# Second attention: one key projection for both key heads and a copy across partitions; two norms and the last updates re-ordered

**Profiler page.** One profiled execution on the slowest core, in us unless ns is written; L12 is line 12 of the kernel. 1 busy time (PEld: TensorE's weight loads), 2 busy tenths in 40 slices (PEclk: granted clock), 3 DMA queues, 4 the chain that ended last, 5 costly groups with the idle time before them and its releaser, 6 DMA issues.

```text
span 1953.9 us, 31066 instructions; the slowest of 8 cores (1945.7 to 1953.9 us)
## 1 busy us (share of the span) xinstructions
PE 1829.5 (94%) x10240; PEld 829.9 (42%) x10240; DVE 1201.8 (62%) x1723; ACT 643.1 (33%) x944; POOL 158.9 (8%) x180
## 2 busy tenths in 40 slices
PE   2899999999999998998887999999999999999996
PEld 1334444444444443444333444444444444444442
DVE  1376666666667834665775434356776666666677
ACT  2552111111114645773787222234611111111144
POOL 1000000000000000126542000000000000000000
PEclk9899999999999998999998999999999999999998
DMA  9943324333112553331220411071021111111114
GB/s 186 224 87 51 67 46 70 62 55 55 34 33 98 143 106 77 58 80 39 68 66 17 104 32 33 17 194 44 1 55 33 23 23 32 33 33 33 33 44 172
DMA packets 20711, 129.88 MB, mean 66 GB/s; under 512 B 2384, under 2 KB 3152, under 8 KB 11344
## 3 DMA queue, kind: packets, MB, share of 16 engines
q0 software_dynamic: 12672, 74.89, 22.7%
q1 hardware_dynamic: 7888, 53.02, 7.5%
HBM read 179.19 MB, written 23.59 MB: 104 GB/s over the span
## 4 chain that ended last, share of the span: by engine, by line
PE 84%; DVE 4%; DMA 4%; issue 4%; ACT 3%; POOL 1%; another core or an unknown queue 0%; DVEq 0%; ACTq 0%; POOLq 0%; SPq 0%
PE ps L578 38%; PE ps L535 20%; PE ps L594 19%; PE ps L723 2%; DMA ada<-w_ada 2%; PE ps L681 2%; PE ps L564 2%; DVE tmpn L1012 1%; ACT sqb L849 1%; DMA nv_na<-vst 1%; DMA wslot<-f1w 1%; POOL ropet L1139 1%; DMA wslot<-f2w 1%; DVE xT L950 1%; PE ps L552 1%
## 5 line engine op out<-in xcount | busy, mean ns | idle before, releaser
L578 PE MATMUL ps<-hT,wslot 128*128 128x512 bf16 x3520 | 839.4, 381 | 17.1 <-ACT hT L810 14.6
L950 DVE SCALAR_TENSOR_TENSOR xT<-ps,scal,xT 128x512 f32<-128x512 f32 x880 | 620.6, 744 | 217.9 <-PE ps L594 217.0
L578 PEld LDWEIGHTS ps<-hT,wslot 128*128 128x128 bf16 x3520 | 346.0, 98 | 441.3 <-issue 32.0
L594 PE MATMUL ps<-actb,wslot 128*128 128x512 bf16 x1760 | 456.1, 381 | 10.6 <-DVE xT L950 6.3
L820 ACT ACTIVATE sgb<-ps 128x512 f32<-128x512 f32 x220 | 130.9, 595 | 803.7 <-PE ps L578 803.4
L594 PEld LDWEIGHTS ps<-actb,wslot 128*128 128x128 bf16 x1760 | 169.7, 98 | 222.2 <-issue 24.2
L939 DVE TENSOR_TENSOR actb<-ps,sgb 128x512 bf16<-128x512 f32 x220 | 152.1, 691 | 161.6 <-PE ps L578 158.2
L535 PE MATMUL ps<-hT,w_g 128*128 128x512 bf16 x640 | 144.7, 379 | 0.0
L1033 DVE TENSOR_TENSOR tmpn<-ps,tmpn 128x512 f32<-128x512 f32 x80 | 55.3, 692 | 121.6 <-PE ps L535 121.6
L846 ACT ACTIVATE sqb<-tmpn 128x1024 bf16<-128x1024 f32 (+4 forms) x104 | 96.9, 948 | 74.5 <-DVE tmpn L1012 59.9
L810 ACT ACTIVATE hT<-tmpn,scal 128x512 bf16<-128x512 f32 x120 | 84.1, 720 | 87.8 <-DVE tmpn L927 87.2
(11 more groups left out here) (97 smaller groups left out, 1128.7 us busy)
## 6 DMA issues: line engine op xcount, KB each, us to landing
adas<-w_ada POOLq DMA_DIRECT2D x17, 1024.0 KB, 11.2
wslot<-f1w POOLq DMA_DIRECT2D x11, 1024.0 KB, 9.4
wslot<-f2w POOLq DMA_DIRECT2D x11, 1024.0 KB, 7.9
xT<-x_fm SPq DMA_DIRECT2D x5, 2048.0 KB, 17.9
scrX<-xT SPq DMA_DIRECT2D x5, 2048.0 KB, 7.7
xT<-scrX SPq DMA_DIRECT2D x5, 2048.0 KB, 12.5
y_fm<-xT SPq DMA_DIRECT2D x10, 1024.0 KB, 3.9
csT<-c_cs SPq DMA_DIRECT2D x16, 512.0 KB, 3.5
```

The lines of the kernel that those rows point to most:

```text
L578: mm = e.matmul(banks[u.b], wv[:, c, j * 128:(j + 1) * 128], hT[:, c, tsl(t)], start=(c == 0), stop=(c == 7))
L594: mm = e.matmul(banks[u.b], wdv[:, j, dc * 128:(dc + 1) * 128], actb[k % 3][:, j, :], start=(j == 0), stop=(j == G - 1))
L950: e.scalar_tensor_tensor(xT[:, HOME[t], dc, :], banks[u.b], scal[:, ph, 2, dc, kind(t):kind(t) + 1], xT[:, HOME[t], dc, :], ALU.mult, ALU. ...
```

**Timings so far.**

- median of 3 executions: 1958.69 us (1955.33 to 1966.05)
- the profiled execution: 1955.41 us, span 1953.9 us
- spans of the eight cores: 1945.7 to 1953.9 us
- TensorE busy: 1829.5 us (94%)
- VectorE busy: 1201.8 us (62%)
- ScalarE busy: 643.1 us (33%)
- GpSimd busy: 158.9 us (8%)

**Reference program.**

```
x = x + 0.5 * gt1 * swiglu(modulate(x, norm_ffn1, sh1, sc1), f1_gate, f1_up, f1_down)
y, aux = mixer(modulate(x, norm_mix, shm, scm))
x = x + gtm * y
x = x + 0.5 * gt2 * swiglu(modulate(x, norm_ffn2, sh2, sc2), f2_gate, f2_up, f2_down)
...
y_swa = swa_latent(axial_rope(qb), axial_rope(kb), vb, ck_swa, cv_swa, swa_sink)   # mixer B, latent
...
y_sample = rmsnorm(x, norm_final)
```

**Modification.** The keys of both key heads are projected together, 128 columns at once: key head 0 lands on partitions 0 to 63 and key head 1 on 64 to 127. The projections of keys for attention B are 5 instead of 10 and rotations ahead of it 8 instead of 12. For each tile two DMAs copy the halves to the other partitions of a second buffer, and the first pair of heads waits for them. In the first feed-forward the squares of tiles 3 and 4 are taken at other steps, and their norms are applied over two steps instead of one. In the second feed-forward the final scaling of tile 3 no longer alternates with the last eight updates but stands behind the squares of tile 4. The output of tile 4 is stored in four pieces instead of two.

```diff
-    wk_sw = din("wk_sw", [128, 2048])
+    wk_sw = din("wk_sw", [128, 1024])
...
-    SQ = {0: {(0, 1): (0, 2), (0, 2): (0, 3), (0, 3): (0, 4), (10, 1): (1, 0), (10, 2): (1, 1), (10, 3): (1, 2)},
+    SQ = {0: {(0, 1): (0, 2), (1, 1): (0, 3), (1, 2): (0, 4), (10, 1): (1, 0), (10, 2): (1, 1), (10, 3): (1, 2)},
...
-    NM = {0: {(1, 1): (0, 2), (1, 2): (0, 3), (1, 3): (0, 4), (9, 3): (1, 0, 0), (10, 2): (1, 0, 4), (9, 4): (1, 1, 0),
+    NM = {0: {(1, 1): (0, 2), (0, 2): (0, 3, 0), (1, 2): (0, 3, 4), (0, 3): (0, 4, 0), (1, 3): (0, 4, 4), (9, 3): (1, 0, 0), (10, 2): (1, 0, 4), (9, 4): (1, 1, 0),
...
             down(ph, *pend[0], dc)
-            if ph == 2:
-                scale(3, 3, range(dc, dc + 1))
...
-                fillers([("ks", 0, t), ("ks", 1, t)])
-                fillers([("qs", 0, t)])
+                fillers([("ks", 0, t), ("qs", 0, t)])
...
     squares(3, 4)
+    scale(3, 3)
     norm(3, 4)
     scale(3, 4)
...
-        return n // 3 if n < 12 else n - 8
+        return n // 2 if n < 8 else n - 4
...
+        def pair_keys(s, at0, n):
+
+            if s.br == 0:
+                return [kn[s.c % 2][:, at0:at0 + n]] * 2
+            return [ks[:, (s.c // 2 + hh) % 2, at0:at0 + n] for hh in range(2)]
...
+                            if s.c == 0:
+                                for t in (0, 1) if s.t == 0 else (min(s.t + 1, 3),) if s.t < 4 else (4,):
+                                    e.wait_ge(d_dup[t], 32)
...
-                            mm = e.matmul(ps[:, s.slot + hh, off:off + n], kk[lo], qq[lo], start=(i == 0), stop=True,
+                            mm = e.matmul(ps[:, s.slot + hh, off:off + n], kk[hh][lo], qq[lo], start=(i == 0), stop=True,
...
+            def change_over(t):
+
+                for lo, hi in ((0, 64), (64, 0)):
+                    e.dma_start(out=ks[hi:hi + 64, 1, tsl(t)], in_=ks[lo:lo + 64, 0, tsl(t)]).then_inc(d_dup[t], 16)
+
             store(("vs", 0, 4))
             for n in range(len(ropes)):
-                if n == 12:
-                    for kv in range(2):
-                        store(("ks", kv, 4))
+                if n == 8:
+                    store(("ks", 0, 4))
+                    change_over(4)
+                if ropes[n][0] == "ks":
+                    e.wait_ge(r_done, n + 1)
+                    change_over(ropes[n][2])
...
             for t in range(NT):
-                for h in range(2):
-                    e.wait_ge(fin_norm, 8 * t + 4 * h + 4)
+                k = 4 if t < 4 else 2
+                for c in range(0, NCH, k):
+                    e.wait_ge(fin_norm, 8 * t + c + k)
```

More of the change, by code:

```diff
@@ L134, in build @@
     nv_na = dout("nv_na", [4, 128, 512])
-    nk_sw = dout("nk_sw", [2, 64, 512])
+    nk_sw = dout("nk_sw", [128, 512])
     nv_sw = dout("nv_sw", [512, 128])
@@ L189, in build @@
     stores["vs", 0, 4] = len(stores)
-    for kv in range(2):
-        stores["ks", kv, 4] = len(stores)
+    stores["ks", 0, 4] = len(stores)
     FIRST = [(g, t) for t in range(NT) for g in range(2)]
@@ L383, in build @@
         d_kv = [sem(f"d_kv{i}") for i in range(2)]
+        d_dup = [sem(f"d_dup{i}") for i in range(NT)]
         d_y = sem("d_y")
@@ L436, in build @@
         w_qs = put("w_qs", [128, NCH, 512], BF16, W0 + 4096)
-        w_ks = put("w_ks", [128, NCH, 256], BF16, W0 + 12288)
+        w_ks = put("w_ks", [128, NCH, 128], BF16, W0 + 12288)
         w_vs = put("w_vs", [128, NCH, 128], BF16, W0 + 16384)
@@ L653, in pe @@
                                 e.wait_ge(r_done, rope_no["qs", s.c, s.t] + 1)
-                                e.wait_ge(r_done, rope_no["ks", s.c // 2, min(s.t + 1, 3)] + 1)
+                                e.wait_ge(r_done, rope_no["ks", 0, min(s.t + 1, 3)] + 1)
                             else:
-                                for u in (u_pj["qs", s.c, 4], u_pj["ks", s.c // 2, 4]):
+                                for u in (u_pj["qs", s.c, 4], u_pj["ks", 0, 4]):
                                     e.wait_ge(ps_free[u.b], u.done)
+                            if s.c == 0:
+                                for t in (0, 1) if s.t == 0 else (min(s.t + 1, 3),) if s.t < 4 else (4,):
+                                    e.wait_ge(d_dup[t], 32)
                     q = (qn if s.br == 0 else qs)[s.c % 2]
@@ L661, in pe @@
                         kk = ckn[:, s.c, s.m * 128:(s.m + 1) * 128] if s.br == 0 else cks[:, s.c // 2, s.m * 128:(s.m + 1) * 128]
-                        todo.append((0, TILE, kk, q[:, tsl(s.t)]))
+                        todo.append((0, TILE, [kk, kk], q[:, tsl(s.t)]))
                     elif s.kind == "pr":
@@ L665, in pe @@
                             k0 = TS + i * 256 + s.m * 128
-                            kk = kn[s.c % 2][:, k0:k0 + 128] if s.br == 0 else ks[:, s.c // 2, k0:k0 + 128]
-                            todo.append((i * 256, 256, kk, q[:, TS + i * 256:TS + (i + 1) * 256]))
+                            todo.append((i * 256, 256, pair_keys(s, k0, 128), q[:, TS + i * 256:TS + (i + 1) * 256]))
                     elif s.kind == "na":
@@ L670, in pe @@
                             k0 = s.g * TILE + b * 128
-                            todo.append((off, n, kn[s.c % 2][:, k0:k0 + 128], grid(q[:, tsl(s.t)])[:, rows, cols]))
+                            todo.append((off, n, pair_keys(s, k0, 128), grid(q[:, tsl(s.t)])[:, rows, cols]))
                     else:
@@ L675, in pe @@
                             n = 128 * (n1 - n0 + 1)
-                            todo.append((off, n, ks[:, s.c // 2, mb * 128:(mb + 1) * 128], q[:, n0 * 128:(n1 + 1) * 128]))
+                            todo.append((off, n, pair_keys(s, mb * 128, 128), q[:, n0 * 128:(n1 + 1) * 128]))
                             off += n
@@ L757, in store @@
                 e.wait_ge(ps_full[u.b], u.full)
-                lo = slice(0, 64) if key[0] == "ks" else slice(0, 128)
                 if n < 4:
@@ L762, in store @@
                         e.wait_ge(tm_full, 2 * NT * NCH)
-                    buf = vst[n]
+                    buf = vst[n][:]
                 else:
@@ L769, in store @@
                     buf = kvst[n % 2]
-                e.copy(buf[lo, :], banks[u.b][lo, :]).then_inc(ps_free[u.b], 1)
+                e.copy(buf, banks[u.b]).then_inc(ps_free[u.b], 1)
             e.wait_ge(d_prm, 16)
@@ L1178, in store @@
                 else:
-                    dst, src = nk_sw[key[1]], kvst[n % 2][0:64, :]
+                    dst, src = nk_sw, kvst[n % 2]
                 e.dma_start(out=dst, in_=src).then_inc(d_kv[n % 2], 16)
@@ L1213, in sp @@
             for t in range(NT):
-                for h in range(2):
-                    e.wait_ge(fin_norm, 8 * t + 4 * h + 4)
-                    e.dma_start(out=y_fm[t, :, h * 2048:(h + 1) * 2048],
-                                in_=xT[:, HOME[t], 4 * h:4 * h + 4].rearrange("p c n -> p (c n)")).then_inc(d_y, 16)
-            e.wait_ge(d_y, 16 * 2 * NT)
+                k = 4 if t < 4 else 2
+                for c in range(0, NCH, k):
+                    e.wait_ge(fin_norm, 8 * t + c + k)
+                    e.dma_start(out=y_fm[t, :, c * TILE:(c + k) * TILE],
+                                in_=xT[:, HOME[t], c:c + k].rearrange("p c n -> p (c n)")).then_inc(d_y, 16)
+            e.wait_ge(d_y, 16 * (2 * NT + 2))
             for d in d_st:
@@ L1326, in _prep @@
     wqk = [np.concatenate([w[:, i * 128:(i + 1) * 128], w[:, 512 + i * 128:512 + (i + 1) * 128]], axis=1) for i in range(4)]
-    kb = w[:, 2048:2176].reshape(D, 2, 1, 64)
-    wks = np.concatenate([kb, kb], axis=2).reshape(D, 256)
     wbn, wbs = f(w_branch_na)[0], f(w_branch_swa)[0]
@@ L1344, in _prep @@
         "wv_na": tight(rows(w[:, 1024:1536]).reshape(128, 4096)), "wqk_na": tight(np.stack([rows(a).reshape(128, 2048) for a in wqk])),
-        "wq_sw": tight(rows(w[:, 1536:2048]).reshape(128, 4096)), "wk_sw": tight(rows(wks).reshape(128, 2048)),
+        "wq_sw": tight(rows(w[:, 1536:2048]).reshape(128, 4096)), "wk_sw": tight(rows(w[:, 2048:2176]).reshape(128, 1024)),
         "wv_sw": tight(rows(w[:, 2176:2304]).reshape(128, 1024)), "w_mg": tight(np.stack(mg)),
```

**Estimate beforehand.** The prediction took the start of attention B to be bound by the rotary chain, not by TensorE. Its savings, 10.6 + 4 + 2.5 = 17 us, gave 1941 us, range 1934 to 1949.

**Effect.** The edit saved 1.1% of the run time.

The kernel after took 1936.16 us (median of four executions, 1934.74 to 1937.72). Its ratio to the kernel before, timed beside it, is 0.9885 with a 95% interval of 0.9861 to 0.9909, which is 18 to 27 us less; executions in which the cores of one die showed a lower clock and took longer are left out of the ratio and of the medians here. The forecast was 1941 us in a range from 1934 to 1949.

The account below looks back on a forecast made before the run.

Parts of the forecast that it names:

- GpSimd's chain of rotations: Start of attention B: GpSimd's multiplies follow each other 2.65 us apart, so VectorE and then TensorE wait for rotations.
- four rotations less: Start of attention B: twelve rotations become eight, saving 4 x 2.65 = 10.6 us, counted on GpSimd.
- the copy that the first scores need: Start of attention B: issued near 910, about 10 us before scores could start near 920, so it should be hidden.
- The case on the other side: Attention B: second key tile's copies need 32 us, first scores near 942, time about 1963 us; chance of slower 0.03.
- spreading two norms: First feed-forward: scalings of tiles 3 and 4 over two steps each remove most of two wait clusters, 4 us.
- the scalings behind the updates: End of the kernel: eight scalings hide under the statistics and a 2.21 us wait on VectorE, saving 1.5 us.
- the halved last store: End of the kernel: the last store is half as large, saving about 1 us.

**Why the prediction was right, and where its sizes were off.**

**Main cause: a shorter chain of rotations.** The prediction said that GpSimd's chain of rotations bounds the start of attention B, and that four rotations less are worth 4 x 2.65 = 10.6 us. The runs show it. From the first key projection to the first merge matmul the cores took 169.9 us before and 159.7 us after, 10.2 us less, and the first band of scores on VectorE came 11.27 us sooner in the median. On the slowest cores it came 11.1 us sooner; 10.2 us of that lie ahead of the last rotation's multiply on VectorE (33.0 us after the first key projection before, 22.8 us after) and 0.9 us behind it, which the prediction did not count. It is the rotations and not the 40 matmuls that count: with these matmuls put back (8.6 us) and the rotations left out, the first band came only 2.5 us later; with two more adds per key tile on GpSimd and no matmuls put back it came 7.3 us later, near the 3 x 2.49 = 7.5 us of adds that stand ahead of it. The key change alone took 11 to 18 us off the kernel before (ratio 0.9927). That the whole stretch comes out so near 10.6 us is in part luck: with the key change alone it was 13.2 us shorter, and the 3 us between the two go with falls of the clock in the middle of attention B, which the prediction did not consider and no run explains.

**The copies are hidden, as said.** The prediction had the copy that the first scores need issued about 10 us ahead of them. It was issued at 907.25 us, and those scores came at 917.00 us. The ten copies of 64 KB landed in 2.0 us in the median, and no wait of TensorE in that stretch goes back to one. The case on the other side, copies that take 32 us, was far off. The Trainium skill, "DMA: Bandwidth & Descriptors", section "Anatomy of one DMA — SWDGE (gpsimd) path", gives a DMA about 2.0 us of fixed cost and bytes / 436e9 beside it, by which a copy of 64 KB on that path would take an estimated 2.15 us. The copies here go through SyncE's queue, and their 2.0 us lie near it.

**The first feed-forward was sized too small.** The prediction counted 4 us for spreading two norms; attention A began 5.1 us earlier in the kernel after and 5.9 us earlier with the norms, last scalings and stores alone. The waits for normalized tiles went from 6.5 to 3.2 us, 3.3 us less. The term left out is what the waits do to TensorE's clock: before, after a cluster of waits of 0.40, 1.54 and 0.94 us, the granted clock fell from the full level of 2.4 GHz to 1.2 GHz for some microseconds (0.88 in the mean from 160 to 164 us and 0.69 from 164 to 168 us, together 1.7 us lost on core 1), and TensorE did 14 matmuls in 4 us in place of 20. The 3.3 us and the 1.7 us make 5.0 us. This fall is on all sixteen core traces of the two kernels with the old norms and on none of the sixteen of the kernel after and of the kernel with the new norms alone. The Trainium skill, "TensorE: Matmul & The Clock Gate", section "Why this matters for your kernels", warns that long idle gaps between bursts of matmuls put the clock back to half. Here it fell with no single gap above 1.55 us, behind the second of two like clusters on all sixteen cores and behind the first on six of them only; what decides it is not shown.

**The end: the order was worth it, the smaller store was not.** The prediction gave 1.5 us to the scalings behind the updates and 1 us to the halved last store. From the first of the last eight updates to the end of the last scaling the kernel after needs 1920.79 + 10.68 - 1915.52 = 15.95 us; before it was 18.25 us, from 1931.09 to 1949.34. That is 2.3 us, the same on all eight cores, because the first eight scalings now fill the wait of 2.21 us for the statistics; the 1.5 us were too few. From the last scaling to the end of the span, while the last stores land, it was 4.54 us before and is 4.48 us now on the slowest cores: nothing. On the other cores of the kernel after this tail is longer, up to 6.75 us (median of the eight 5.50 us against 4.57 us before), so that the last stage gained only 1.6 us in the median. With the norms, scalings and stores alone the tail was 4.48 us in the median and the stage gained 2.6 us; why it grew in the kernel after is not shown. The landing times on the slowest cores, in the last microseconds of before (first fence) and after (second fence), count, KB and median us to landing:

```profile
y_fm<-xT SPq DMA_DIRECT2D x2, 1024.0 KB, 4.0
```

```profile
y_fm<-xT SPq DMA_DIRECT2D x4, 512.0 KB, 4.0
```

A store of half the size took as long. No store of 512 KB ran apart from others here, so the reason stays open.

**The sum.** 10.6 + 4 + 2.5 = 17 us were forecast (17.1 us, which from 1958.7 us gives 1941.6 us and not 1941). The medians of the cores' spans differ by 18.25 us: 10.2 us at the start of attention B, 5.1 us in the first feed-forward, 1.6 us at the end, and 1.5 us in attention A, whose code did not change and which was not counted. Two terms were too large and two too small, so that their errors partly cancel in the sum. The timed executions differ by 22.5 us with an interval from 18 to 27. Of the three executions of the kernel before behind this figure one took 1966.05 us, and the five that enter the ratios of the experiments took 1954.5 to 1957.1 us, so at least a part of what lies between 18.25 and 22.5 us is scatter of the kernel before.

**What to carry to other kernels.**

Count a saving on the engine whose chain ends the wait, not on the engine that does the removed work: here the 40 removed matmuls counted 2.5 us of 8.6 us at the first scores, and four rotations less on a helper engine were worth 10 us. A wait of TensorE can cost more than its length, because the clock may fall behind it: 3.3 us of waits less gave 5.1 us. A smaller last piece of a store need not end the kernel sooner: here 512 KB landed in the same 4.0 us as 1024 KB.

**What the runs showed of the hardware that was not expected.**

TensorE that does 8.6 us of useless matmuls during a wait finished a stretch sooner, in the one profiled execution of each kernel. With each key projection done twice, the stretch from the first key projection to the first merge matmul was 156.2 us against 159.7 us, medians of eight cores. In the second 16 us of it TensorE was busy 15.16 us at the full granted clock, against 9.52 us at 0.79, and the clock stayed full on all eight cores for 128 us, where the kernel after lost it on all eight in the third 8 us and on seven again at about 90 us. The whole kernel's time does not confirm a gain (ratio to before 0.9916, 0.9868 to 0.9965, against 0.9885, 0.9861 to 0.9909), so it is shown for the stretch alone. Why the clock falls again in the middle of attention B in some kernels and not in others with the same code there was not tried.
